# The tiles of a two-layer decoder trunk moved by 32 bytes in SBUF

### What is the reference?

```python
def chunk_gmlp(h, w_in, v_gain, w_s, b_s, w_out):
    u, v = jnp.split(jax.nn.gelu(h @ w_in), 2, axis=-1)
    v = rmsnorm(v, v_gain).reshape(B, nc, GM_CHUNK, GM_GROUPS, GM_GROUP_DIM)
    sv = jnp.einsum('gts,bcsgd->bctgd', w_s * causal, v) + b_s.T[:, :, None]
    return (u * sv.reshape(B, S, GM_WIDTH)) @ w_out
...
    def expert_block(args):
        xb, e = args
        return (jax.nn.silu(xb @ w1[e]) * (xb @ w3[e])) @ w2[e]
...
    for i in range(DEPTH):
        hn = rmsnorm(h, mix_norm[i])
...
            h = h + chunk_gmlp(hn, a_w_in[j], a_v_gain[j], a_w_s[j], a_b_s[j], a_w_out[j])
...
            h = h + dsa_attention(hn, rope_q, rope_i, b_w_in[j], b_w_out[j])
        h = h + hier_moe(rmsnorm(h, ffn_norm[i]), moe_w_group[i], ...)
        gate = jax.nn.sigmoid(rmsnorm(h, ple_norm[i]) @ ple_w_gate[i])
        h = h + gate * (p[i] @ ple_w_proj[i])
    return rmsnorm(h, final_norm)
```

### What does the change do?

The router's bias takes 192 bytes in place of 160, so every tile behind it moves up by 32 bytes. In two stages a small tile of 32 bytes moves to the end: `bs` in the gMLP's second product, and `y_at` in the experts' stage. What lies behind these two stays at its old address: `upto`, `ssv`, `rv`, `v`, `u` and the `zT` tiles, which start at a multiple of 64 bytes, and the experts' `xT`, `silu_out`, `small` (g) and `yo`, which start 32 past one. The weights (`raw`, `hi`, `lo`, `w_hi`, `w_lo`) come to lie at multiples of 64 in every stage. Instructions, sizes and waits are the same.

```diff
@@ stage_gmlp_out
         wsT = sb("wsT", [P, GM_GROUPS, P])
-        bs = sb("bs", [P, GM_GROUPS])
         upto = sb("upto", [P, P])
...
         row_gain, row_xn, row_xT, row_junk, row_small = sb("row_gain", [P, D]), sb("row_xn", [P, 2, D]), sb("row_xT", [P, 2, D]), sb("row_junk", [P, D]), sb("row_small", [P, 3, NT])
+        bs = sb("bs", [P, GM_GROUPS])
@@ class RouterWeights
         self.w = ctx.enter_context(nc.sbuf_tensor(f"{name}_w", [P, KD, NG + NE], F32))
-        self.bias = ctx.enter_context(nc.sbuf_tensor(f"{name}_bias", [P, NG + NE], F32))
+        self.bias = ctx.enter_context(nc.sbuf_tensor(f"{name}_bias", [P, 48], F32))[:, 0:NG + NE]
@@ stage_experts
-        x_at, y_at = sb("x_at", [P, 1], I32), sb("y_at", [P, 1], I32)
+        x_at = sb("x_at", [P, 1], I32)
...
         yo = sb("yo", [P, 2, D])
+        y_at = sb("y_at", [P, 1], I32)
```

### What does the profiler show before the change?

One profiled execution on the slowest core, in us unless ns is written; L12 is line 12 of the kernel. 1 busy time (PEld: TensorE's weight loads), 2 busy tenths in 40 slices (PEclk: granted clock), 3 DMA queues, 4 the chain that ended last, 5 costly groups with the idle time before them and its releaser, 6 DMA issues. The chain is left out here.

```text
span 2911.5 us, 31392 instructions
## 1 busy us (share of the span) xinstructions
PE 2666.6 (92%) x11890; PEld 2071.2 (71%) x11890; DVE 1882.4 (65%) x2550; ACT 1538.3 (53%) x1705; POOL 180.6 (6%) x156
## 2 busy tenths in 40 slices
PE   6999979993999999988989998698958999999998
PEld 5888868882888888876855443354846888888877
DVE  4112233536898898867444888664347989998864
ACT  4212120222788878866233555454317788787864
POOL 0000000001011111100000000100001111111100
PEclk9999999996999999998999999799978999999999
DMA  3222253216999999985011000001138999999851
GB/s 143 105 80 105 77 205 102 87 58 226 361 387 386 382 379 382 375 308 217 15 42 58 1 29 0 10 1 52 53 127 303 383 380 380 384 389 388 330 211 51
DMA packets 129828, 578.86 MB, mean 199 GB/s; under 512 B 29072, under 2 KB 33296, under 8 KB 75024
## 3 DMA queue, kind: packets, MB, share of 16 engines
q1 hardware_dynamic: 108080, 534.88, 48.3%
q0 software_dynamic: 19296, 33.60, 3.1%
q10 hardware_dynamic: 2304, 8.39, 0.7%
HBM read 549.52 MB, written 63.96 MB: 211 GB/s over the span
## 5 line engine op out<-in xcount | busy, mean ns | idle before, releaser
L1438 DVE TENSOR_TENSOR exp_w_lo<-experts_raw,exp_w_hi 128x2048 fp32r<-128x2048 f32 x400 | 909.3, 2289 | 146.3 <-ACT exp_w_hi L1435 137.6
L1435 ACT CAST exp_w_hi<-experts_raw 128x2048 fp32r<-128x2048 f32 x400 | 763.5, 1913 | 188.2 <-PE exp_ph L355 93.5
L353 PE MATMUL exp_ph<-exp_w_hi,exp_xT_hi 128*128 128x512 f32 x1200 | 477.2, 398 | 10.8 <-DVE exp_xT_lo L1426 10.6
L355 PE MATMUL exp_ph<-exp_w_hi,exp_xT_lo 128*128 128x512 f32 x1200 | 470.7, 392 | 0.0
L354 PE MATMUL exp_ph<-exp_w_lo,exp_xT_hi 128*128 128x512 f32 x1200 | 469.5, 391 | 0.0
L353 PE MATMUL exp_py<-exp_w_hi,exp_small 128*128 128x512 f32 x672 | 273.0, 406 | 16.0 <-DVE exp_small L1432 8.2
L353 PEld LDWEIGHTS exp_ph<-exp_w_hi,exp_xT_hi 128*128 128x128 f32 x1200 | 227.5, 190 | 57.8 <-DVE exp_xT_lo L1426 11.8
L355 PE MATMUL exp_py<-exp_w_hi,exp_small 128*128 128x512 f32 x672 | 265.8, 396 | 0.0
L354 PE MATMUL exp_py<-exp_w_lo,exp_small 128*128 128x512 f32 x672 | 265.0, 394 | 0.0
L355 PEld LDWEIGHTS exp_ph<-exp_w_hi,exp_xT_lo 128*128 128x128 f32 x1200 | 226.5, 189 | 49.0
L354 PEld LDWEIGHTS exp_ph<-exp_w_lo,exp_xT_hi 128*128 128x128 f32 x1200 | 227.0, 189 | 45.6
(11 more groups left out here) (342 smaller groups left out, 3917.2 us busy)
## 6 DMA issues: line engine op xcount, KB each, us to landing
experts_raw<-in_moe_w SPq DMA_DIRECT2D x400, 1024.0 KB, 7.6
gm_in_chunks<-in_a_w_in SPq DMA_DIRECT2D x8, 2048.0 KB, 8.5
gmlp_rows<-gin_act_out SPq DMA_DIRECT2D x64, 256.0 KB, 2.0
gout_v<-gmlp_rows SPq DMA_DIRECT2D x16, 512.0 KB, 4.9
gout_u<-gmlp_rows SPq DMA_DIRECT2D x16, 512.0 KB, 4.0
gout_raw<-in_a_w_out SPq DMA_DIRECT2D x16, 512.0 KB, 7.9
experts_raw<-in_ple_w_gate SPq DMA_DIRECT2D x8, 1024.0 KB, 6.2
at_in_chunks<-in_b_w_in SPq DMA_DIRECT2D x4, 2048.0 KB, 9.4
```

What stands on the lines that cost most here:

```text
L353: nc.tensor.matmul(out, x[0], w[0], start=first, stop=False)
L355: return nc.tensor.matmul(out, x[1], w[0], start=False, stop=last)
L1435: return nc.scalar.copy(w_hi[:, slot], raw[:, source])
L1438: return nc.vector.tensor_tensor(w_lo[:, slot], raw[:, source], w_hi[:, slot].bitcast(F32), ALU.subtract)
```

### How long did it take before?

| | |
|---|---|
| time, median of 3 runs | 2915.75 us (2914.58 to 2918.68) |
| the profiled execution | 2913.41 us, span 2911.5 us |
| mean granted clock of TensorE | 0.957 |
| TensorE matmul busy | 2666.6 us (92%) |
| VectorE busy | 1882.4 us (65%) |
| ScalarE busy | 1538.3 us (53%) |
| fp32r matmuls of 512 columns, by the rows of the three passes | experts 3 x 1872, gMLP in 3 x 512, gMLP out 3 x 256, attention out 3 x 128 |
| HBM read, written | 549.52 MB, 63.96 MB |

### What happened to the run time?

The edit cost 1.0% of the run time.

The changed kernel takes 2945.94 us (median of 4, 2941.66 to 2948.39) against 2915.16 us before (median of 4): ratio 1.0104, 95% interval 1.0092 to 1.0117. It is 31 us slower.

The account below looks back on a forecast made before the run. The prediction took TensorE to bound the kernel where the change acts. Gains of 45 us in the experts, 20 in the gMLP's first product and 10 in the other two summed to 75 us, giving 2840 us, range 2805 to 2942.

Parts of the forecast that it names:

- TensorE bounds the stage: Experts' stage: TensorE busy for the whole of 100 us at full clock, VectorE with 89.66 us and ScalarE 80.06 us.
- only the rate of a matmul can change: Whole kernel: no instruction is added or removed, only the split weights move to a multiple of 64 bytes.
- The step that failed: All fp32r stages: a matmul takes 227 ns, not 213; the 13 ns were taken for the price of the odd 32 bytes.
- the 75 us to be won: Whole kernel: experts 45 us, gMLP's first product 20 us, gMLP's second product and attention's output together 10 us.
- 45 us had been counted: Experts' stages: 5616 matmuls at 13 ns could give 73 us, cut to 45 for VectorE's load and handshakes.
- 20 us had been counted: gMLP's first product: 1536 matmuls at 13 ns each give back 20 us.
- a third case: All such matmuls: the 13 ns are fixed whatever the address, leaving 2916 us; chance 0.22 for within 0.2%.
- The way named for the other side: Experts and gMLP's second product: operands in unlike 64-byte halves cost 7 ns a matmul, giving 2950 us; slower had chance 0.26.
- Its 39 us: Experts' stages: operands become unlike and 5616 matmuls lose 7 ns each, 39 us.
- Its 5 us of gain: gMLP's second product: its operands stop being unlike in their 64-byte halves, which wins 5 us.

### Why the kernel became slower and the prediction failed

The change made the kernel 31 us slower, 2945.94 us against 2915.16. The cause is that the experts' weights (the moving operand) moved by 32 bytes and the x and g tiles that are multiplied with them (the stationary one) did not. The distance of the two tiles' starts in a partition, stationary less moving, went from 256 to 224, modulo 512, and the mean step of the experts' 5712 fp32r matmuls from 227.7 to 233.3 ns, which is 32 us on an engine that is busy all the time in these stages. With the x and g tiles moved along, and all weights left at their new addresses, the kernel took 2914.21 us against 2914.61 before. With the x and g tiles alone moved by 32 bytes in the old kernel, it took 2944.22 us against the same 2914.61.

Point by point:

- That TensorE bounds the stage, and that only the rate of a matmul can change, held. The matmuls that fit in 100 us fell from 477 to 466, and the other engines and the transfers slowed with them (VectorE 89.66 to 88.45 us busy, DMA 388 to 379 GB/s). The subtraction took 2290 ns after and 2289 before, the cast 1911 and 1913. The Trainium skill's page "SBUF — State Buffer", section "SBUF: two separate sides", says that transfers and engines cannot slow one another in SBUF. The trace agrees as far as it goes: 389 GB/s went into moved raw buffers in the kernel whose x and g tiles moved along, and its matmuls came every 227.5 ns, as before the change (227.7).
- The step that failed was taking the 13 ns by which a matmul exceeds its 512 columns at 2.4 GHz for the price of weights that start 32 bytes past a multiple of 64. All of the 75 us to be won hung on it. The experts, where 45 us had been counted, lost 32; with their x and g tiles moved along, weights at multiples of 64 and the old distance gave a step of 227.5 ns in place of 227.7 and no shorter time. The gMLP's first product has its weights at a multiple of 64 after the change and its mean step stayed at 226.7 ns, where 20 us had been counted; the attention's output did not gain either (227.4 before, 227.7 after). The 13 ns are there at either address, as a third case with a chance of 0.22 had it, but that case left out the distance; where they come from was not tried.
- The evidence for that step was a comparison across kinds, and misread by 3 ns. The spatial passes of the gMLP, with their moving operand at a multiple of 64, were taken to come every 213 ns, with 0.40 us for the last of 8; it takes 0.38 us, and their starts are 216.2 ns apart. So only 11 of the 13 ns were missing there. They are full float32 passes of 256 columns and need about two cycles for a column at 2.4 GHz, not one. With this operand moved to 32 past a multiple of 64 they still took 1.89 us for 8, as before. The two stages differed in more than the address, and the address was given the credit.
- The way named for the other side, that it costs 7 ns when one operand starts at a multiple of 64 bytes and the other 32 past one, and that the experts lose 39 us, had the right sign and nearly the right size, but the wrong rule. Its 39 us became 32, since the whole mean rose by 5.6 ns only: one step in six had taken 230 ns or more already before the change. Its 5 us of gain in the gMLP's second product did not come: both operands lay at multiples of 64 there after the change, 64 apart, and a matmul still took 233.4 ns. In the experts, a shift by 64 bytes that keeps both operands in like halves cost as much (2946.19 us against 2914.61). What counts is the distance: 0 and 256 modulo 512 are quick; 64, 96, 224, 320 and 384 are slow, 384 the mildest of those tried in the experts (2938.57 us against 2914.61).
- The row that would have shown it stood in the trace before: the gMLP's second product took 234 ns for each matmul and its first 227, with the same shape, the same three passes and the same granted clock (1.00). It was read as a risk, and a slower kernel given a chance of 0.26. The next question, what the distance of the two operands is in the quick stages, has the answer 0, 0 and 256 against 96.

Why the distance matters is only argued. The load of the next stationary tile starts with the running matmul (both at 1003.26 us in the trace after), so both operands are probably read from SBUF at once, and reads whose starts are a multiple of 256 bytes apart may get into each other's way less often. No run looked at that. The Trainium skill's page "SBUF — State Buffer", section "Who interferes with whom", lists the two reads of TensorE, moving operand and LDWEIGHTS, as independent. These runs do not fit that: with nothing changed in the experts' stage but where the x and g tiles and the output tiles behind them start, the step of the matmuls went from 227.7 to 233.2 ns, and the measurement decides.

### What carries over to other kernels?

Where fp32r matmuls with a new stationary tile each run back to back, look at the start of the stationary tile less that of the moving one: 0 modulo 256 bytes was right in every stage and kernel here; other widths than 512 columns and narrower types were not tried, and full float32 passes of 256 columns did not care (216.2 ns at 0, 416 and 448). A small tile put between two large ones can change it unseen, so give small tiles their own corner, or pad them; and move both operands or neither. A slower step in one of two stages with the same instructions is a lead, not noise: bringing the one slow stage of the old kernel to distance 0 made it 6 us faster (2908.23 us against 2914.39).

### What did the runs show of the hardware that was not expected?

The step of an fp32r matmul of 512 columns with a load of 128 columns beside it depends on the distance of the operands' starts, by stage and kernel:

| distance modulo 512 | where | mean step |
|---|---|---|
| 0 | gMLP first product; experts' x tiles 256 up; gMLP second product with z tiles moved | 226.7; 227.7; 227.3 ns |
| 256 | experts before; experts' x tiles following the weights | 227.7; 227.5 ns |
| 64 | gMLP second product after | 233.4 ns |
| 96 | gMLP second product before | 234.1 ns |
| 224 | experts after; x tiles alone moved | 233.3; 233.2 ns |
| 320 | experts' x tiles 64 up | 233.4 ns |
| 384 | experts' x tiles 128 up | 232.6 ns |

The place of either tile relative to 64 bytes does not matter by itself: the gMLP's first product has a mean step of 226.7 ns with both tiles 32 past a multiple of 64 and with both at one. No other distance was tried for fp32r. The full float32 spatial passes, 256 columns with a load of 128 columns beside each, come every 216.2 ns at distances of 416, 448 and 0 alike. Even at a good distance the step is 227 ns and not the 213 ns of 512 columns at 2.4 GHz. The Trainium skill's page "TensorE: Matmul & The Clock Gate", section "Back-to-back issue gap", gives N/2.4 + 2.5 ns for a single matmul's gap, 216 ns for 512 columns; no stage of fp32r matmuls here had a mean step below 226.7 ns.
